# Turning input rows and gathered expert rows by halves of 64 rows

**Trace summary.** One profiled execution on the slowest core, in us unless ns is written; L12 is line 12 of the kernel. 1 busy time (PEld: TensorE's weight loads), 2 busy tenths in 40 slices (PEclk: granted clock), 3 DMA queues, 4 the chain that ended last, 5 costly groups with the idle time before them and its releaser, 6 DMA issues. The chain is left out here.

```text
span 2101.3 us, 29089 instructions
## 1 busy us (share of the span) xinstructions
PE 1866.4 (89%) x11611; PEld 1649.9 (79%) x11611; DVE 1216.4 (58%) x1278; ACT 817.0 (39%) x1173; POOL 393.6 (19%) x387
## 2 busy tenths in 40 slices
PE   7999999989997899899787989966999999999960
PEld 6899999978886898788646989755888888888850
DVE  4344433316664330578645444328988988888846
ACT  5211111103332241233225222124777777777722
POOL 0000000026540230322230000004611111111103
PEclk9999999999996999999967999977999999999985
DMA  7354555344334966754445424337999999999947
GB/s 236 133 163 160 172 165 170 133 164 139 119 109 122 238 174 166 234 175 166 143 152 157 136 83 155 120 142 259 411 401 404 410 406 405 405 401 405 400 187 270
DMA packets 202471, 472.37 MB, mean 225 GB/s; under 512 B 34581, under 2 KB 160309, under 8 KB 189280
## 3 DMA queue, kind: packets, MB, share of 16 engines
q1 hardware_dynamic: 140416, 321.84, 43.3%
q0 software_dynamic: 16720, 73.60, 10.4%
q10 hardware_dynamic: 45200, 75.06, 9.7%
HBM read 375.53 MB, written 121.93 MB: 237 GB/s over the span
## 5 line engine op out<-in xcount | busy, mean ns | idle before, releaser
L2881 DVE TENSOR_TENSOR k_w_lo<-expert_raw,k_w_hi 128x4096 fp32r<-128x4096 f32 x96 | 424.2, 4421 | 71.0 <-ACT k_w_hi L2825 71.0
L2825 ACT CAST k_w_hi<-expert_raw 128x4096 fp32r<-128x4096 f32 x96 | 348.6, 3634 | 106.8 <-PE k_pu L74 67.4
L72 PE MATMUL a_acc<-a_w_hi,x_hi 128*128 128x256 f32 x648 | 186.0, 287 | 0.0
L73 PE MATMUL a_acc<-a_w_lo,x_hi 128*128 128x256 f32 x648 | 184.0, 284 | 0.0
L74 PE MATMUL a_acc<-a_w_hi,x_lo 128*128 128x256 f32 x648 | 184.0, 284 | 0.0
L72 PEld LDWEIGHTS a_acc<-a_w_hi,x_hi 128*128 128x128 f32 x648 | 125.2, 193 | 0.1
L73 PEld LDWEIGHTS a_acc<-a_w_lo,x_hi 128*128 128x128 f32 x648 | 125.2, 193 | 0.0
L74 PEld LDWEIGHTS a_acc<-a_w_hi,x_lo 128*128 128x128 f32 x648 | 125.0, 193 | 0.0
L72 PE MATMUL k_pu<-k_w_hi,k_x_hi 128*128 128x512 f32 x256 | 104.9, 410 | 8.6 <-DVE k_w_lo L2881 8.6
L72 PE MATMUL k_po<-k_w_hi,k_h_hi 128*128 128x512 f32 x256 | 102.4, 400 | 10.6 <-DVE k_h_lo L2902 10.6
L72 PE MATMUL k_pg<-k_w_hi,k_x_hi 128*128 128x512 f32 x256 | 102.0, 398 | 2.6 <-DVE k_x_lo L2886 2.6
(11 more groups left out here) (485 smaller groups left out, 4780.0 us busy)
## 6 DMA issues: line engine op xcount, KB each, us to landing
expert_raw<-in_w_expert_gate SPq DMA_DIRECT2D x32, 2048.0 KB, 9.9
expert_raw<-in_w_expert_up SPq DMA_DIRECT2D x32, 2048.0 KB, 11.7
expert_raw<-in_w_expert_down SPq DMA_DIRECT2D x32, 2048.0 KB, 11.3
m_T<-in_cache_kv_w SPq DMA_DIRECT2D x72, 256.0 KB, 4.2
scratch_o_moe<-k_out ACTq DMA_DIRECT2D x32, 512.0 KB, 11.3
a_w<-in_w_in SPq DMA_DIRECT2D x15, 1024.0 KB, 7.2
scratch_u_tm<-m_T ACTq DMA_DIRECT2D x81, 128.0 KB, 2.0
scratch_o_moe<-e_zeros POOLq DMA_DIRECT2D x8, 1024.0 KB, 5.8
```

The source lines that it names most:

```text
L72: nc.tensor.matmul(out, one_pass(a_hi), one_pass(b_hi), start=(i == 0), stop=False)
L73: nc.tensor.matmul(out, one_pass(a_hi), one_pass(b_lo), start=False, stop=False)
L2825: nc.scalar.copy(one_pass(w_hi[:, kind, :]), raw[:, c % NRAW, :]).then_inc(s_hi, 1)
L2881: nc.vector.tensor_tensor(one_pass(w_lo[:, kind, :]), raw[:, c % NRAW, :], w_hi[:, kind, :], ALU.subtract).then_inc(s_lo, 1)
```

**Timings so far.**

| what | value |
|---|---|
| time, median of 3 (lowest to highest) | 2100.85 us (2098.72 to 2105.83) |
| the profiled execution's own time | 2103.01 us |
| its span | 2101.3 us |
| TensorE matmul busy | 1866.4 us (89%) |
| TensorE weight load busy | 1649.9 us (79%) |
| VectorE busy | 1216.4 us (58%) |
| ScalarE busy | 817.0 us (39%) |
| granted TensorE clock, mean | 0.939 of full |
| transposes of input rows | 72, median 273 ns as recorded |
| transposes of gathered rows | 256, median 274 ns as recorded |

**Reference program.**

```python
xn = _rms_norm(x, norm1_w)
u = xn @ w_in                       # 1024 -> 6928
...
def run_block(args):                # one block of 128 rows that chose one expert
    xb, e = args
    hb = jax.nn.silu(xb @ w_eg[e]) * (xb @ w_eu[e])
    return hb @ w_ed[e]
```

**Modification.** Each 128x128 transpose becomes two: one from rows 0 to 63, one from rows 64 to 127, with the matching 64x64 corner of the identity. The results of the upper halves lie together in one PSUM bank of 2 KB per partition, those of the lower halves in the other. The copies out of PSUM read and write the same elements in another order.

```diff
@@ -65,6 +65,20 @@
     dve.drain()
 
 
+def turn_by_row_halves(nc, out, columns, ident):
+
+    for k, value in enumerate(columns):
+        for half in range(2):
+            rows = slice(64 * half, 64 * half + 64)
+            last = nc.tensor.transpose(out[:, half, k, :], value[rows, :], ident[rows, rows])
+    return last
+
+
+def by_rows(x):
+
+    return x.rearrange("p k (h c) -> p h k c", h=2)
+
+
 def product(nc, out, pairs):
 
     n = len(pairs)
@@ -119,6 +133,9 @@
         acc = [ctx.enter_context(nc.psum_tensor(f"a_acc{i}", [128, 512], f32)) for i in range(NACC)]
         turned = ctx.enter_context(nc.psum_tensor("a_turned", [128, 2, KT, 128], f32))
         pt = [turned[:, i, 0:4, :] for i in range(2)]
+
+        def turned_x(n):
+            return turned[:, n % 2, :, :].rearrange("p a c -> p (a c)").rearrange("p (h k c) -> p h k c", h=2, k=KT)
         p_dt = turned[:, 1, 4:8, :].rearrange("p a b -> p (a b)")
 
         s_const, s_cw, s_eps, s_row, s_row_bc = sm("const"), sm("cw"), sm("eps"), sm("rowt"), sm("rowbc")
@@ -228,7 +245,7 @@
                 def low_x(n):
                     cols = slice(n * 128, (n + 1) * 128)
                     dve.wait_ge(s_xhi, n + 1)
-                    nc.vector.tensor_tensor(one_pass(x_lo[:, :, cols]), turned[:, n % 2, :, :], x_hi[:, :, cols], ALU.subtract
+                    nc.vector.tensor_tensor(one_pass(by_rows(x_lo[:, :, cols])), turned_x(n), by_rows(x_hi[:, :, cols]), ALU.subtract
                                             ).then_inc(s_xlo, 1)
 
                 def split_block(b):
@@ -334,7 +351,7 @@
 
                 def high_x(n):
                     act.wait_ge(s_turned, n + 1)
-                    nc.scalar.copy(one_pass(x_hi[:, :, n * 128:(n + 1) * 128]), turned[:, n % 2, :, :]).then_inc(s_xhi, 1)
+                    nc.scalar.copy(one_pass(by_rows(x_hi[:, :, n * 128:(n + 1) * 128])), turned_x(n)).then_inc(s_xhi, 1)
 
                 def store_tm(i, n, m):
                     q, j = FIRST_UNIT[i] + m, n * TILES + m
@@ -429,9 +446,8 @@
                     pe.wait_ge(s_xn, n + 1)
                     if n >= 2:
                         pe.wait_ge(s_xlo, n - 1)
-                    for k in range(KT):
-                        last = nc.tensor.transpose(turned[:, n % 2, k, :], xn[:, n % 3, k * 128:(k + 1) * 128], ident[:, :])
-                    last.then_inc(s_turned, 1)
+                    turn_by_row_halves(nc, turned_x(n), [xn[:, n % 3, k * 128:(k + 1) * 128] for k in range(KT)], ident
+                                       ).then_inc(s_turned, 1)
 
                 def free_acc(q):
                     if q >= NACC:
@@ -2692,7 +2708,7 @@
         act_g, hid = sb("act", [128, FF]), sb("hid", [128, FF])
         h_hi, h_lo = sb("h_hi", [128, KF, 128]), sb("h_lo", [128, KF, 128])
         out = sb("out", [128, 2, D])
-        p_x = pb("px", [128, KT, 128])
+        p_x = pb("px", [128, 2, KT, 64])
         p_g, p_u = [pb(f"pg{u}", [128, FF]) for u in range(2)], pb("pu", [128, FF])
         p_h, p_o = pb("ph", [128, KF, 128]), pb("po", [128, 2, 512])
 
@@ -2826,7 +2842,7 @@
 
                 def turned_hi(n):
                     act.wait_ge(s_xt, n + 1)
-                    nc.scalar.copy(one_pass(x_hi[:, n % 2, :, :]), p_x[:, :, :]).then_inc(s_xhi, 1)
+                    nc.scalar.copy(one_pass(by_rows(x_hi[:, n % 2, :, :])), p_x[:, :, :, :]).then_inc(s_xhi, 1)
 
                 def silu(n):
                     act.wait_ge(s_gate, n + 1)
@@ -2883,7 +2899,7 @@
 
                 def turned_lo(n):
                     dve.wait_ge(s_xhi, n + 1)
-                    nc.vector.tensor_tensor(one_pass(x_lo[:, n % 2, :, :]), p_x[:, :, :], x_hi[:, n % 2, :, :],
+                    nc.vector.tensor_tensor(one_pass(by_rows(x_lo[:, n % 2, :, :])), p_x[:, :, :, :], by_rows(x_hi[:, n % 2, :, :]),
                                             ALU.subtract).then_inc(s_xlo, 1)
 
                 def hidden(n):
@@ -3052,9 +3068,7 @@
                     if n > 0:
                         pe.wait_ge(s_xlo, n)
                     cols = rows[:, n % 2, :].rearrange("p (a k) -> p k a", k=KT)
-                    for k in range(KT):
-                        last = nc.tensor.transpose(p_x[:, k, :], cols[:, k, :], ident[:, :])
-                    last.then_inc(s_xt, 1)
+                    turn_by_row_halves(nc, p_x, [cols[:, k, :] for k in range(KT)], ident).then_inc(s_xt, 1)
 
                 def weighted(acc, kind, xs, k0, k1, width, c0):
                     pairs = []
```

**Effect.** The edit hardly moved the run time (+0.50%).

| what | before | after |
|---|---|---|
| time, median of 13 runs each (lowest to highest) | 2104.40 us (2097.78 to 2106.82) | 2114.84 us (2106.42 to 2119.35) |
| ratio, 95% interval | | 1.0050 (1.0039 to 1.0061) |
| span of the profiled execution | 2101.3 us | 2114.4 us |
| TensorE instructions | 11611 | 11939 |
| period of one expert block | 18.160 us | 18.500 us |

The kernel became 0.5% slower, 10.4 us by the medians. (The period is the time from one turn to the same turn of a later block, divided by the blocks between: 490.32 us over 27 blocks before, 481.00 us over 26 after.) The copies out of PSUM cost what they did.

What follows compares the result with a forecast made beforehand. TensorE was taken to set the pace where the change acts most. A turn would go from 0.81 us to likeliest 0.9 us (0.6 to 1.15); 41 times 0.09 us, about 4 us more, gave 2104 us, range 2093 to 2117.

Steps and rivals of the forecast that it cites:

- TensorE sets the pace in the expert stage, so a turn's cost is passed on 32 times: Expert stage: TensorE is always busy, so what turning 128 gathered rows (eight transposes, 0.81 us) costs reaches the end 32 times.
- A half turn costs about 0.06 us, by the step of short 16-row transposes and of 64-row products: Each turn's sixteen 64-row transposes: about 0.06 us each, 0.96 us together; with full overlap 0.03 us each, 0.5 us together.
- Going into the small shape and out of it costs 0.1 to 0.2 us: Both ends of a turn on TensorE: 0.1 to 0.2 us for going in and out, estimated from 0.09 us.
- 41 turns times 0.09 us: Expert and projection turns: each goes from 0.81 us to likeliest 0.9 us, about 4 us more over 41 turns.
- The strongest way to the other side, halves running side by side with their loads, 8 us won: All 41 turns: each falls to 0.6 us, giving 2092 us; faster by over 0.3% had chance 0.20.
- The other risk, halves that don't overlap and loads that add up, 15 us or more: Half turns on TensorE: no overlap and loads adding up add 15 us or more; slower by over 0.3% had chance 0.38.
- The DMA queues would swallow part of a gain: Expert stage, DMA queues almost full beside TensorE: they would swallow part of a gain but none of a loss; no size given.

**Why the prediction was right in its range and wrong in its terms.**

The forecast was 2104 us with a range of 2093 to 2117 us and slower by over 0.3% at a chance of 0.38; measured were 2114.84 us, 0.5% slower. The direction and the range held; the size did not: about 4 us more were forecast, from the 2100.85 us known then, and 10.4 us measured, from 2104.40 us. The class that was called likeliest, within 0.3% at 0.42, did not come. That the range held was in part luck: its upper end came from a dear half turn and cheap ends, where the half turns are cheaper and the ends dearer.

**The main cause.** In every one of the 32 expert blocks TensorE must change from 128-row to 64-row work and back, which costs about 0.4 us, and the half transposes win back only 0.08 us of it. They win so little because their weights are read from every eighth column of the gathered rows: they start every 0.051 us there, against 0.029 us where the columns are neighbours. A block's period grew from 18.160 to 18.500 us, and 32 x 0.34 us = 10.9 us, against 10.4 us measured. The price of the change of shape was shown by one extra 64-row transpose per block in the old kernel: 0.45 us more per period, 2118.15 us in all. The part of the spaced reading was shown by letting the new half turns read neighbouring columns: the period fell to 18.110 us and the time to 2101.10 us, level with the old kernel (ratio 0.9998, 0.9985 to 1.0010).

- *TensorE sets the pace in the expert stage, so a turn's cost is passed on 32 times.* Right. The period followed the turn to about a hundredth of a microsecond: the stretch from the four transposes ahead to the second product behind grew by 0.33 us (1.59 to 1.92 us), the period by 0.34 us. With one extra 64-row transpose both grew by 0.45 us, and with half turns of neighbouring columns the stretch shrank by 0.04 us and the period by 0.05 us.
- *A half turn costs about 0.06 us, by the step of short 16-row transposes and of 64-row products.* Near for the expert stage (0.051 us), but one price was taken for both places, and in the projection it is 0.029 us. It left out how the source lies in memory: whole transposes hide that (0.111 us with neighbouring columns, 0.112 us with spaced ones), half transposes don't.
- *Going into the small shape and out of it costs 0.1 to 0.2 us.* This is the term that was mis-sized. It measured 0.38 us with half turns of neighbouring columns: their steps need 0.47 us in place of 0.90 us, 0.43 us less, but only 0.05 us of that is left in the period. It measured 0.40 us with the lone 64-row transpose: 0.45 us less its own 0.05 us. The estimate came from the 0.09 us that the first short transpose was late. For the way in that was right (the turn starts 0.55 us behind the four transposes where it started 0.46 us behind them); the way out, about 0.3 us, was hardly counted. There the next load no longer runs ahead over the change: in the old kernel the next product's load starts 0.27 us before the turn's record ends, in the new one 0.07 us before.
- *41 turns times 0.09 us.* The 0.09 us came from a turn of 0.9 us, which is the middle between two cases (0.6 us with full overlap, 1.15 us with none) and the sum of neither. What a turn costs grew by 0.34 us, to 1.15 us on that scale, the top of the range. Two errors of opposite sign met in it: sixteen half turns cheaper than forecast without overlap (0.82 us, not 0.96 us), ends dearer by 0.2 us or more. And the nine turns of the projection don't count at all: with the change made there alone the kernel took 2103.74 us, ratio 1.0004 (0.9992 to 1.0017).
- *The strongest way to the other side, halves running side by side with their loads, 8 us won.* Its mechanism is real: with all upper halves ahead of all lower ones the steps rose from 0.029 to 0.050 us and from 0.051 to 0.084 us, and the time to 2127.04 us (the PSUM bank changes with that order too, and for neighbouring columns no run separates the two). Even so it wins nothing, since at its best (0.029 us) it gives back 0.43 us per turn and the ends take 0.38 us.
- *The other risk, halves that don't overlap and loads that add up, 15 us or more.* It did not come, since the halves alternate. Forced by the order of all upper halves first, it cost 24.6 us over the old kernel on the same chip, in one run of each.
- *The DMA queues would swallow part of a gain.* Not settled: their rate went with the period (404 GB/s before, 398 GB/s after). No kernel here shortened the period by more than 0.05 us, and of that little they swallowed nothing.

The price of the change of shape could have been read in the profile before. In the attention part eight 64-row products stand between dense ones, starting at 523.00 us. The prediction took from them only what they last, 0.71 us. Their neighbours and loads tell the rest:

```profile
522.56 0.34 PE L596 MATMUL c_gate_acc<-x_lo,c_gate_w_hi 128*128 128x384 f32 x1
522.73 0.34 PE L597 MATMUL c_gate_acc<-x_hi,c_gate_w_lo 128*128 128x384 f32 x1
523.65 0.45 PE L595 MATMUL c_gate_acc<-x_hi,c_gate_w_hi 128*128 128x384 f32 x1
523.93 0.33 PE L596 MATMUL c_gate_acc<-x_lo,c_gate_w_hi 128*128 128x384 f32 x1
```

```profile
523.00 0.52 PEld L871 LDWEIGHTS c_ps<-c_kT,c_qT 64*128 64x128 f32 x8 [0.25 <-issue]
```

From the last product ahead to the second one behind, 1.20 us pass. Two ordinary steps of 0.17 us and eight of the 64-row steps, (0.52 - 0.187) / 7 = 0.048 us each with a load of 187 ns, make 0.72 us. The profile shows no wait for another engine there. About 0.5 us is left for the way in and out, two to five times the 0.1 to 0.2 us that was taken.

The Trainium skill, "TensorEngine Tiling (Array Packing)", Key Properties, says that changing the tiling mode drains the TensorE, while tiles of one mode can load and multiply in parallel. This case's traces agree with both, with about 0.4 us per change there and back, and with 0.029 us per half turn when the halves alternate against 0.050 us within one half. The Trainium skill, "SBUF — State Buffer", in the section on the DMA port swizzle, says that SBUF has 16-byte lines and that each access to a new line pays a penalty; columns eight fp32 elements apart touch a new line each time. The traces agree as far as the load goes, 203 ns against 138 ns in the medians of the two halved kernels.

**What to carry to other kernels.**

Small-shape work on TensorE pays an entrance fee: count the changes of shape, not only the instructions, and price one change from the neighbours of small-shape work that the profile already has, by the gaps before and behind it and the loads that no longer run ahead; here it is 0.4 us there and back against a turn of 0.9 us. Eight transposes between two dense products are too short a run for splitting by rows. At best a whole transpose of 0.111 us becomes two half ones of 0.029 us, 0.053 us less, so about eight of them pay for one change there and back. That a longer run whose halves alternate would gain is an estimate from these numbers; no run here had one. Before splitting, look at how the loaded operand lies: a spaced read that a large shape hides becomes the limit of a small one.

**What the runs showed of the hardware that was not expected.**

- A load of 64 rows x 128 columns and its 64-column transpose can start every 0.029 us when halves alternate and columns are neighbours, against 0.111 us for a whole transpose: two half turns need just over half of one whole turn's time.
- The Trainium skill, "TensorE: Matmul & The Clock Gate", section LDWEIGHTS, gives a load's time as its columns divided by 1.2, in ns, which is 107 ns for 128 columns whatever the rows. The recorded loads of neighbouring columns agree that the rows hardly matter (138 ns for 64 rows, 141 ns for 128). As the step of a stream of 64-row loads the measurement decides against the 107 ns: even within one half, load and transpose together start every 0.050 us.
- Reading every eighth fp32 element lengthens the recorded load from 138 to 203 ns and the step of half turns by 0.022 us when halves alternate, and by 0.034 us within one half (0.050 us in the projection, 0.084 us in the expert stage), while a whole transpose's step changes by 0.001 us.
